# Expert weight chunks four and later issued after the last token-row copy

## The edit

SyncE waits, ahead of the fourth chunk of the first expert in each layer, until ScalarE has made its fifth copy to `h2tok`. Since its instructions run in order, all later chunks are issued after that point too. The three chunks before it are issued as they were.

```diff
                 for g in range(CHUNKS_ALL):
                     e, n = divmod(g, NCH)
                     w, k, c, _ = CHUNKS[n]
+                    if g == 3:
+                        sp.wait_ge(s["h2tok"], seen("h2tok", TT))
+                        seen.settle()
                     if g >= RAWS:
                         sp.wait_ge(s["msplit"], seen("msplit", 0) + g - RAWS + 1)
                         seen.settle()
```

## The computation

```python
h2 = rms_norm(x, lp['rms2_g']) * (1 + sc2) + sh2
x = x + g2 * expert_choice_ffn(h2, lp['w_router'], lp['w1'], lp['w3'], lp['w2'])

def expert_choice_ffn(h, w_router, w1, w3, w2):
    cap = CAPACITY_FACTOR * L // N_EXPERTS
    aff = jax.nn.softmax(jnp.einsum('bld,de->ble', h, w_router).astype(jnp.float32), axis=-1)
    gate, idx = lax.top_k(jnp.swapaxes(aff, 1, 2), cap)
    xs = jax.vmap(lambda hb, ib: hb[ib])(h, idx)
    hid = jax.nn.silu(jnp.einsum('becd,edf->becf', xs, w1)) * jnp.einsum('becd,edf->becf', xs, w3)
    ye = jnp.einsum('becf,efd->becd', hid, w2) * gate[..., None].astype(h.dtype)
```

## Baseline

| | us |
|---|---|
| median of three runs | 2903.57 |
| profiled execution, its own time | 2908.88 |
| span of its profile | 2907.1 |
| TensorE busy (matmul) | 2741.6 (94%) |
| VectorE busy | 1952.1 (67%) |
| ScalarE busy | 1540.5 (53%) |
| weight chunks `m_raw`, median from issue to landing | 10.3 (384 of 1024 KB) |

### One profiled run, no edit

One profiled execution on the slowest core, in us unless ns is written; L12 is line 12 of the kernel. 1 busy time (PEld: TensorE's weight loads), 2 busy tenths in 40 slices (PEclk: granted clock), 3 DMA queues, 4 the chain that ended last, 5 costly groups with the idle time before them and its releaser, 6 DMA issues.

```text
span 2907.1 us, 41654 instructions
## 1 busy us (share of the span) xinstructions
PE 2741.6 (94%) x17059; PEld 2215.5 (76%) x17059; DVE 1952.1 (67%) x2019; ACT 1540.5 (53%) x1983; POOL 348.4 (12%) x239
## 2 busy tenths in 40 slices
PE   6999998999979999999989999999999599999998
PEld 5988887999955666666689888789999466666666
DVE  3276657853447888888843666687534588888886
ACT  4245545323246777777642555542232577777774
POOL 0411100000020011111122101100000211111110
PEclk9999999999989999999999999999999799999999
DMA  7232332213459999999832233312222699999995
GB/s 282 65 109 81 99 101 74 88 59 109 164 193 334 375 370 375 375 370 372 312 128 80 76 107 110 106 52 77 77 88 102 219 353 375 372 374 368 375 374 217
DMA packets 359662, 605.61 MB, mean 208 GB/s; under 512 B 13040, under 2 KB 148336, under 8 KB 356656
## 3 DMA queue, kind: packets, MB, share of 16 engines
q1 hardware_dynamic: 346160, 551.67, 53.5%
q0 software_dynamic: 13312, 51.28, 5.8%
HBM read 572.62 MB, written 30.28 MB: 207 GB/s over the span
## 4 chain that ended last, share of the span: by engine, by line
PE 65%; DMA 15%; DVE 10%; ACT 5%; issue 4%; POOL 1%; SPq 0%; DVEq 0%; ACTq 0%; POOLq 0%
PE ps L1395 18%; PE ps L1397 18%; PE ps L1396 18%; DMA m_raw<-in_w 13%; DVE m_lo L1315 3%; PE ps L1590 3%; DVE zc L1052 2%; PE ps L1623 2%; PE ps L1612 2%; PE ps L1440 1%; DMA raw<-in_w_in 1%; DVE stats L1090 1%; POOL m L521 1%; ACT probs L557 1%; ACT o_tok L576 1%
## 5 line engine op out<-in xcount | busy, mean ns | idle before, releaser
L851 ACT CAST m_hi<-m_raw 128x2048 fp32r<-128x2048 f32 x384 | 732.8, 1911 | 301.0 <-DMA m_raw<-in_w 285.3
L1315 DVE TENSOR_TENSOR m_lo<-m_raw,m_hi 128x2048 fp32r<-128x2048 f32 x384 | 861.2, 2283 | 21.9 <-PE ps L1397 10.4
L1395 PE MATMUL ps<-h_hi,w_hi 128*128 128x384 f32 (+2 forms) x1408 | 441.3, 313 | 13.0 <-DVE h_lo L1011 9.1
L1396 PE MATMUL ps<-h_lo,w_hi 128*128 128x384 f32 (+2 forms) x1408 | 436.5, 310 | 0.0
L1397 PE MATMUL ps<-h_hi,w_lo 128*128 128x384 f32 (+2 forms) x1408 | 436.3, 310 | 0.0
L1395 PE MATMUL ps<-m_hi,xs_hi 128*80 128x512 f32 x1024 | 406.0, 396 | 3.4 <-DVE xs_lo L1332 3.4
L1396 PE MATMUL ps<-m_lo,xs_hi 128*80 128x512 f32 x1024 | 403.9, 394 | 0.0
L1397 PE MATMUL ps<-m_hi,xs_lo 128*80 128x512 f32 x1024 | 403.2, 394 | 0.0
L1395 PEld LDWEIGHTS ps<-h_hi,w_hi 128*128 128x128 f32 x1408 | 267.7, 190 | 18.6 <-issue 17.7
L1395 PE MATMUL ps<-w_hi,h_hi 128*128 128x256 f32 x960 | 279.7, 291 | 0.0
L1397 PE MATMUL ps<-w_hi,h_lo 128*128 128x256 f32 x960 | 271.5, 283 | 0.0
(11 more groups left out here) (294 smaller groups left out, 4666.6 us busy)
## 6 DMA issues: line engine op xcount, KB each, us to landing
m_raw<-in_w SPq DMA_DIRECT2D x384, 1024.0 KB, 10.3
raw<-in_w_in SPq DMA_DIRECT2D x72, 512.0 KB, 4.9
raw<-in_w_ada SPq DMA_DIRECT2D x64, 512.0 KB, 4.7
raw<-in_w_gate SPq DMA_DIRECT2D x48, 512.0 KB, 4.6
ada_in_a<-in_w_ada SPq DMA_DIRECT2D x10, 1024.0 KB, 14.4
raw<-in_w_proj_a SPq DMA_DIRECT2D x16, 512.0 KB, 4.0
raw<-in_w_out SPq DMA_DIRECT2D x16, 512.0 KB, 6.2
x_kept<-x POOLq DMA_DIRECT2D x2, 2560.0 KB, 10.3
```

What stands on the lines that cost most here:

```text
L851: nc.scalar.copy(m_hi[:, g % HIS], m_raw[:, g % RAWS]).then_inc(s["m_high"], 1)
L1315: nc.vector.tensor_tensor(m_lo[:, g % LOS], m_raw[:, g % RAWS], m_hi[:, g % HIS].bitcast(F32), ALU.subtract).then_inc(s["msplit"], 1)
L1395: pe.matmul(out, wh, xh, start=first, stop=False, skip_group_check=True)
L1396: pe.matmul(out, wh, xl, start=False, stop=False, skip_group_check=True)
```

## Timing with the edit

The kernel needs nearly the same time, 0.33% more.

The kernel became slower: 2914.89 us median against 2904.53 us, ratio 1.0033 with a 95% interval of 1.0022 to 1.0043, that is 9.6 us (6.4 to 12.5). The execution that was profiled took 2912.5 us, with a span of 2910.7 us.

A forecast was written before the change was run, and what follows sets the result against it. The expert-stage entry chain, then full DMA at 374 GB/s, was taken to bound the stretch. Store 1.5 us (layer 1) + 0 (layer 0) and gathers 0.5 + 0.5 made 2.5 us: 2906.1 us, between 2900.5 and 2912.

The forecast's parts named there:

- What bounds the stretch: Expert-stage entry, each layer: copies, last store, gather, first products form the chain; then DMA, full at 374 GB/s, passes on delays.
- The weights would not be late: Three held 1 MB chunks per layer, about 8.4 us at 374 GB/s, land before TensorE wants them.
- The price of contention for the last store: Last row store beside the held loads: about 1.5 us longer in layer 1, 0 counted in layer 0.
- The gather: Gather of the first expert's rows: from 7.97 us towards 8.5 us, about 0.5 us more in each layer.
- The way to a slower kernel: Chunk packets delay last store and gather 2.5 us each, both layers: 10 us, 2913.6 us; slower by over 0.2%: chance 0.15.

## Afterwards

### Why the prediction was wrong

The main cause: in each layer three 1 MB weight loads were moved to the moment when the last 0.5 MB store of token rows is under way, and the store, which everything waits for, then landed 3.4 us later in layer 0 (5.56 to 8.95 us) and 4.2 us later in layer 1 (4.03 to 8.24 us) after its issue. The gather behind it grew by 0.3 and 0.9 us. These four terms make 8.8 us, and the way up to the store's issue adds 0.5 us; the first products came 9.3 us later in sum, and the kernel took 9.6 us longer (6.4 to 12.5). With three loads added whose data nothing reads, issued at the same moment, and the first six weight chunks at their old place, it took as long: 2916.78 us, ratio 1.0032.

Point by point:

- *What bounds the stretch.* The prediction put the last store, the gather and the first products in one chain, and said that a delay of the first products pushes the weight stream back. This held in the main. In the one pair of profiles part of the delay had gone again by the end of the sixteen experts. The tile view of `slot_of_token` shows the first product after them, in layer 0 and layer 1 before:

```profile
L1862 PE MATMUL ps<-slot_of_token,ye_hi x16: 218/378/774, 1450.5 to 1461.8; 80*128 80x512 f32 x8, 80*128 80x128 f32 x8
...
L1862 PE MATMUL ps<-slot_of_token,ye_hi x16: 220/378/774, 2883.8 to 2895.2; 80*128 80x512 f32 x8, 80*128 80x128 f32 x8
```

  and after:

```profile
L1865 PE MATMUL ps<-slot_of_token,ye_hi x16: 220/327/480, 1451.8 to 1461.6; 80*128 80x512 f32 x8, 80*128 80x128 f32 x8
...
L1865 PE MATMUL ps<-slot_of_token,ye_hi x16: 221/379/738, 2887.5 to 2898.8; 80*128 80x512 f32 x8, 80*128 80x128 f32 x8
```

  Counted from the update of `x` (832.44 and 830.96 us, 2265.59 and 2265.18 us) that is 618.1 and 620.8 us in layer 0, 618.2 and 622.3 us in layer 1: 2.8 of 4.0 us and 4.1 of 5.3 us were left. The sum of these, 6.9 us, and the whole 9.3 us both lie within the interval of the total.

- *The weights would not be late.* This held too. With the chunks held until all stores had landed, so later still, the kernel took 2906.07 us, ratio 1.0001 (0.9992 to 1.0009).

- *The price of contention for the last store: the step that failed.* The prediction took 1.5 us for layer 1 and nothing for layer 0; they were 4.2 and 3.4 us. The 1.5 us was the difference of the two stores before, 5.56 us in layer 0 and 4.03 us in layer 1, on the belief that weight loads ran beside the first and not the second. Full DMA engines (403 GB/s from 864 to 866 us) were read as weight traffic. The DMA view of the kernel before, from 862 to 868 us in layer 0, has one queue only, that of the stores (GB/s in 40 slices; then packets, MB, share of 16 engines):

```profile
GB/s 328 382 410 355 382 437 355 410 300 437 355 437 410 410 382 410 410 410 355 382 410 437 410 382 437 437 219 82 55 55 27 27 27 27 27 0 0 0 0 0
...
## 3 DMA queue, kind: packets, MB, share of 16 engines
q0 software_dynamic: 455, 1.62, 68.0%
issues: line engine op xcount, KB each, median us to landing
h_rows<-h2tok POOLq DMA_DIRECT2D x1, 512.0 KB, 5.6
```

  So neither of the two stores had weights beside it, and their difference gave no price for contention. What made it 1.5 us is seen in part: the last microsecond of layer 0's store ran at 27 to 55 GB/s, as if one or two of the 16 engines were still at work. The view from 856 to 862 us shows what layer 1 has not, one packet of the queue named `instruction` (q8), and it shows the weights beside the first stores (q1):

```profile
q0 software_dynamic: 393, 1.58, 65.6%
q1 hardware_dynamic: 420, 0.83, 37.3%
q8 instruction: 1, 0.02, 0.9%
```

  0.9% of 16 engines' 6 us is 0.9 us of one engine, an estimate that would account for most of the slow end; no run shows it by itself. Layer 0 also had nothing to win back: with the three chunks taken away from its first stores and held until all had landed, its last store still took 5.46 us. The first store of layer 0, which did have weights beside it, took 4.3 us before and 2.9 us in the kernel after, where they were gone. That is contention at work, 1.4 us, and still less than the last store paid. The last store waits behind the other stores of its queue, and the loads slow all of what is left there. In layer 1 that was 1.47 MB from 2295 us on, moved at 367 GB/s alone; once SyncE's queue was moving too, from 2297 to 2303 us, the stores kept 128 GB/s, and 4 us became 8.

- *The gather.* 0.5 us was taken for each layer; the rows show 0.3 and 0.9 us, near enough.

- *The way to a slower kernel.* It was named, with 2.5 us for the store and 2.5 us for the gather in each layer, 10 us in all. The total came near it by luck, as the split was another: the store cost 3.8 us per layer and the gather 0.6 us. The way itself, loads crowding the last store in both layers, is what happened, and was given too small a chance.

With the hold in layer 1 alone the kernel took 2911.26 us, ratio 1.0016, 4.6 us, so by difference the other half falls to layer 0. A slight change of order did not save it: with the loads' issue begun 0.1 us behind that of the store the kernel took 2913.46 us, ratio 1.0026, and the last store 9.5 us. The Trainium skill, page "DMA: Bandwidth & Descriptors", section "Issuing engines are not separate DMA queues", says that transfers of all issuing engines run on the same 16 DMA engines and interleave whoever started them. The traces agree: in layer 1 SyncE's queue moved 1.73 MB and GpSimd's 1.31 MB in the same 9 us.

### What to carry to other kernels

In this kernel bulk loads that had landed before a short critical transfer cost it nothing; beside it, they made a store of 4.0 us take 7.6 to 9.8 us, and one of 5.6 us 9.0 to 9.5 us. Where such loads are held at all, hold them until the critical transfer has landed (ratio 1.0001), not until it is issued (1.0026), or leave them early. And before a difference between two transfers is taken as the price of contention, see in the trace by queue what was moving beside each: busy DMA engines do not say whose bytes they carry.

### What was not expected of the hardware

A 0.5 MB store with up to 3 MB of another queue's loads beside it took 7.6 to 9.8 us in the change, with the hold in layer 1 alone, with the extra loads and with the loads behind the store, against 4.0 to 5.6 us alone, and a store issued ahead of the loads by 0.1 us (9.5 us) was no better off than one issued 0.2 us after them (8.2 and 9.0 us). In that kernel the loads' issue began before that of the store (0.53 us) had ended; a wider gap was not run.

In the first microseconds of the mix the engines were busy but moved less: from 2306 to 2308 us in the kernel with the loads behind the store, their shares add up to 98.5% for 0.60 MB, 300 GB/s, where from 2303 to 2305 us of the kernel after the weights alone moved 0.81 MB, 405 GB/s:

```profile
q1 hardware_dynamic: 410, 0.81, 104.7%
```

A mix of stores to HBM and loads from it is not always slower: in the kernel before, from 856 to 862 us, the two queues moved 2.42 MB together, 403 GB/s. There the loads had long been running; in the slow stretches they were starting. What makes the difference stays open.
